# The low halves of the gate weights, made on GpSimd instead of VectorE, in a fused attention and SwiGLU layer

## The diff under test

The function `gate_lo` moves from VectorE's program to GpSimd's, word for word, and its three kinds of call move with it to the same slots: one before the first pair, one for the second gate tile of a pair at the end of the pair's first stage, and one for the first gate tile of the next pair in the pair's third product stage (up and gate of the second tile come last). The semaphore `g_lo` counts as before. The loads, ScalarE's copies and TensorE's order are the same.

```diff
-            def gate_lo(L):
-                dve.wait_ge(g_hi, L + 1)
-                dve.tensor_tensor(gw[L % 4][1][:], gw[L % 4][2][:], r32(gw[L % 4][0][:]), ALU.subtract)\
-                   .then_inc(g_lo, 1)
...
-                    if b == BLOCKS - 1 and s == PS - 3:
-                        gate_lo(0)
...
-                        if i == 3:
-                            gate_lo(4 * pair + 2)
...
-                        if i == 1 and more:
-                            gate_lo(4 * pair + 4)
...
+            def gate_lo(L):
+                pool.wait_ge(g_hi, L + 1)
+                pool.tensor_tensor(gw[L % 4][1][:], gw[L % 4][2][:], r32(gw[L % 4][0][:]), ALU.subtract).then_inc(g_lo, 1)
...
+                    if b == BLOCKS - 1 and s == PS - 3:
+                        gate_lo(0)
...
                         if i == 0:
                             up_lo(4 * pair + 1)
+                        if i == 3:
+                            gate_lo(4 * pair + 2)
...
                     for i in range(4):
                         background(next(slot))
+                        if i == 1 and pair + 1 < PAIRS * BLOCKS:
+                            gate_lo(4 * pair + 4)
                         if p == 1 and b:
                             affine(ln_index(2, b - 1), i)
```

## The program it belongs to

```python
    h = x @ w_in                                       # q | k | v | u
    a_out = _stick_breaking(q, k_all, v_all, start_pos)    # 8 heads of 64
    p_out, new_pool = _pool_mix(u, pool_hist, start_pos, pool_w, pool_scale)
    x1 = _layer_norm(ALPHA * x + mix @ w_out, ln1_g, ln1_b)
    ffn = (jax.nn.silu(x1 @ w_gate) * (x1 @ w_up)) @ w_down
    y = _layer_norm(ALPHA * x1 + ffn, ln2_g, ln2_b)
```

## The kernel as it stood

| | before |
|---|---|
| median of 3 runs | 2800.45 us (2791.95 to 2801.03) |
| the profiled execution: its time, its span | 2792.55 us, 2790.8 us |
| TensorE (PE) busy | 2640.6 us, 95% |
| VectorE (DVE) busy | 1562.6 us, 56% |
| ScalarE (ACT) busy | 1113.2 us, 40% |
| GpSimd (POOL) busy | 1087.8 us, 39% |
| low halves of gate on VectorE (L1687) | 88, median 1217 ns, from 628.3 to 2724.3 us |
| low halves of up on GpSimd (L2050) | 88, mean 2494 ns |

### Its profile

The page is one execution under the profiler, slowest core; times in us unless marked ns, Lnnn a source line. Parts: engine busy times, 40 slices in busy tenths (PEclk is TensorE's granted clock), DMA queues, the critical chain, the costliest instruction groups (busy, mean ns, idle before and its releaser), DMA issues.

```text
span 2790.8 us, 38690 instructions
## 1 busy us (share of the span) xinstructions
PE 2640.6 (95%) x14514; PEld 2256.0 (81%) x14514; DVE 1562.6 (56%) x2123; ACT 1113.2 (40%) x1902; POOL 1087.8 (39%) x949
## 2 busy tenths in 40 slices
PE   8988898998899999999999999989999998999997
PEld 8977798777688897777778978768877896999996
DVE  4466435777332345787664367777776336633335
ACT  3354324565221214655552145554554213222222
POOL 2344225555221215546443145464553213422222
PEclk9999999999997999999999999999999999999999
DMA  6687855674433524344435244344342612322221
GB/s 194 187 237 213 293 171 170 193 223 141 133 91 113 190 78 124 110 121 125 138 89 189 76 121 114 106 124 127 110 110 83 200 61 67 115 91 89 86 84 70
DMA packets 457799, 373.97 MB, mean 134 GB/s; under 512 B 29063, under 2 KB 390911, under 8 KB 457614
## 3 DMA queue, kind: packets, MB, share of 16 engines
q1 hardware_dynamic: 457614, 371.50, 44.4%
HBM read 303.33 MB, written 68.09 MB: 133 GB/s over the span
## 4 chain that ended last, share of the span: by engine, by line
PE 78%; DVE 8%; issue 5%; ACT 4%; DMA 2%; POOL 1%; SPq 1%; DVEq 0%; ACTq 0%; POOLq 0%
PE bank L1207 33%; PE bank L1227 17%; PE bank L1121 8%; PE bank L1061 7%; PE bank L982 4%; PE bank L1027 3%; PE bank L998 3%; DVE left L1617 2%; ACT bank L1316 1%; ACT beta L1315 1%; DVE acc L1727 1%; PE bank L1019 1%; DVE stats L1630 1%; DMA mixT_scratch<-o_lo 1%; DVE later_lad L1787 1%
## 5 line engine op out<-in xcount | busy, mean ns | idle before, releaser
L1207 PE MATMUL bank<-x1T,gw_hi 128*128 128x512 f32 (+1 forms) x3520 | 951.6, 359 | 2.5 <-issue 2.5
L1207 PEld LDWEIGHTS bank<-x1T,gw_hi 128*128 128x128 f32 x3520 | 612.7, 191 | 84.2 <-issue 2.9
L1207 PE MATMUL bank<-x1T,gw_lo 128*128 128x512 f32 (+1 forms) x1760 | 625.7, 356 | 0.0
L2029 POOL TENSOR_TENSOR beta<-beta,left 128x512 f32<-128x512 f32 (+2 forms) x326 | 358.7, 1100 | 475.0 <-DVE left L1617 474.5
L2050 POOL TENSOR_TENSOR gw_lo<-gw_lo_raw,gw_hi 128x1024 fp32r<-128x1024 f32 x88 | 219.5, 2494 | 574.5 <-ACT gw_hi L1363 574.5
L1617 DVE TENSOR_TENSOR_SCAN left<-bank,left,zero_t 128x512 f32<-128x512 f32 (+2 forms) x326 | 364.0, 1117 | 83.9 <-ACT bank L1316 73.4
L1121 PE MATMUL bank<-x1T,gw_hi 128*128 128x256 f32 (+2 forms) x1472 | 362.5, 338 | 17.0 <-POOL gw_lo L2063 14.0
L1306 ACT ACTIVATE aT<-bank 128x512 fp32r<-128x512 f32 (+2 forms) x326 | 173.6, 533 | 506.1 <-PE bank L998 478.5
L1207 PEld LDWEIGHTS bank<-x1T,gw_lo 128*128 128x128 f32 x1760 | 334.6, 190 | 48.8
L1727 DVE TENSOR_TENSOR acc<-bank,acc 128x512 f32<-128x512 f32 x320 | 216.7, 685 | 233.9 <-PE bank L1227 233.7
L1227 PE MATMUL bank<-dw_hi,hT_hi 128*128 128x512 f32 x748 | 306.8, 410 | 37.4 <-DVE acc L1727 22.1
(11 more groups left out here) (168 smaller groups left out, 3883.3 us busy)
## 6 DMA issues: line engine op xcount, KB each, us to landing
gw_lo_raw<-in_w_gate_dram SPq DMA_DIRECT2D x88, 512.0 KB, 4.1
gw_lo_raw<-in_w_up_dram SPq DMA_DIRECT2D x88, 512.0 KB, 4.1
dw_lo_raw<-in_w_down_dram SPq DMA_DIRECT2D x88, 512.0 KB, 4.5
gw_lo_raw<-in_w_in_dram SPq DMA_DIRECT2D x64, 512.0 KB, 4.7
k_st<-kT_scratch SPq DMA_DIRECT2D x160, 128.0 KB, 4.1
v_st<-v_scratch SPq DMA_DIRECT2D x80, 256.0 KB, 4.3
acc<-in_x_prompt_dram SPq DMA_DIRECT2D x32, 512.0 KB, 7.1
q_st<-qT_scratch SPq DMA_DIRECT2D x128, 128.0 KB, 3.9
```

The lines of the kernel that those rows point to most:

```text
L1207: m = pe.matmul(gu_bank(g, n)[:, 0:w], gw[L % 4][a][:, k, :], x1T[x][:, k, first:first + w], start=k == 0 and s == 0, stop=k == KD - 1 and ...
L2029: pool.tensor_tensor(x[:, 0:w], x[:, 0:w], left[n % RL][:, 1:w + 1], ALU.mult).then_inc(a_done, 1)
```

## Measured

New time over old: 1.0063, so slower.

| | before | after |
|---|---|---|
| median time | 2800.45 us (5 runs, 2791.95 to 2804.53) | 2814.3 us (5 runs, 2813.81 to 2819.89) |
| ratio after / before | | 1.0063, 95% interval 1.0044 to 1.0082 |
| span of the profiled execution | 2790.8 us | 2812.2 us (its time 2814.3 us) |
| TensorE busy | 2640.6 us | 2643.8 us |
| VectorE busy | 1562.6 us | 1485.8 us |

The kernel became 0.63% slower: 17.6 us by the ratio, while the two medians are 13.9 us apart. The kernel before scatters (2791.95 to 2804.53 us).

The account below looks back on a forecast made before the run. The prediction took the kernel from 628 us on as bound by TensorE, so only a TensorE wait could move the end. Its terms, -4 + 7 + 1 = +4 us on 2800.45, gave 2804 us, with 2790 to 2824 us for 8 in 10.

Parts of the forecast that it names:

- the likeliest case: Whole kernel: time within 0.3% of 2800.45 us, chance 0.48, against faster 0.17 and slower 0.35.
- GpSimd has the time on average, and after attention the moved work has some 8 us of slack and costs nothing: GpSimd, 39% busy, can hold 88 more subtractions, 211 us; behind attention some 8 us of slack, nothing on the path.
- VectorE freed in front of the down sums gives back 4 us: In front of attention's end, VectorE freed before the down sums may return a quarter of 16.5 us of waits, -4 us.
- GpSimd, already full beside the shifts of the norm, exposes 7 us in three pairs: Second pair of blocks 1 to 3: two more GpSimd subtractions, 4.8 us, half exposed, 3 x 2.4 = +7 us.
- A subtraction on GpSimd slows VectorE beside it, an estimated 1 us: VectorE beside a GpSimd subtraction runs slower (hT_lo 2.25 us against 1.09 us); estimated +1 us reaches TensorE.
- The strongest way to slower: late carries hold up the scan and the next scores, 25 us: Some 25 pairs with attention each expose 1 us of later carry through VectorE's scan to TensorE's scores: 2825 us; slower 0.35.

## Review

### Why the prediction missed the loss, and what caused it

**The main cause.** The change moved 88 subtractions, two for each pair of column tiles. The one for a pair's second gate tile runs on GpSimd at the same moment as hT_lo on VectorE, the low half of the hidden rows, which TensorE needs for its next down products. Both instructions read two operands from SBUF. hT_lo, 0.67 us alone, then ends only 0.55 us after GpSimd's 2.34 us are over, and takes 2.70 us; 19 of 88 took over 2 us, 5 before. TensorE's waits for it grew from 7.9 to 21.6 us. Against 2793.24 us, the median of 21 runs of the kernel before, the whole change lost 21.1 us; with this one kind of subtraction moved alone the kernel lost 13.9 us; with the other kind (the next pair's first gate tile) moved alone, 3.9 us; with all moved and GpSimd made to wait until hT_lo is done it took 2791.62 us, and the loss was gone. The Trainium skill ("SBUF — State Buffer", Who interferes with whom, and Summary: rules for kernel authors) says that a VectorE instruction with two SBUF inputs contends with a GpSimd instruction that reads SBUF, and that the second to issue is fully blocked until the first is done. By that rule hT_lo stands for the rest of GpSimd's subtraction, and the rows agree: 2.34 us of GpSimd's, then 0.55 us. In one place hT_lo stood for two of GpSimd's instructions, as the last section shows. VectorE's aT, which takes one operand from a PSUM bank, stayed at 688 ns in the mean (228 of 128x512) in both kernels.

**What else the collision cost.** The same kind of subtraction held VectorE's norm instruction `acc<-acc,mv,gain`, 1.27 us before and 3.39 us beside it (3.40 us with this kind alone moved), during the down products of pair 22 (pairs counted from 0, 11 to a block of rows), and TensorE waited 2.35 us there for aT instead of 0.23 us. Behind its longer waits TensorE was granted a lower clock: 0.91 in the mean in the down products behind the wait of 2.83 us, 0.92 in those of pair 22, 1.00 in both before. Over the whole kernel its products took 3.2 us longer. With GpSimd held back both stages were at 1.00 again.

**Why here.** ScalarE makes the gate's high half about when VectorE comes to hT_lo, and GpSimd has been idle for it (2.73 us near 1363 us), so it starts at once: the order of the program puts the two beside each other in pair after pair. On VectorE itself the subtraction stood behind hT_lo and could not meet it.

**The forecast** was no change: 2804 us, with 2790 to 2824 us. The measured 2814.3 us lies in the range, on the slower side of its middle; the likeliest case, within 0.3%, did not come. The cause of the loss stood in the sum with 1 us, so that the range held it is luck as far as the mechanism goes. Its steps:

- *GpSimd has the time on average, and after attention the moved work has some 8 us of slack and costs nothing.* It held, though the slack was read for the next pair's first tile alone, the kind of call that proved cheap. From 2467 to 2728 us the kernel after neither gained nor lost (21.3 and 21.2 us behind); GpSimd was 45% busy over the whole span.
- *VectorE freed in front of the down sums gives back 4 us.* A lead of that size came for a time, but not by this way as far as the rows show: the wait for the sums was 11.2 us before and 11.8 us after in the stretch from 900 to 2050 us. With the collision taken out, the kernel ran 3.4 us ahead of before at 1550 us and 5.3 us at 1822 us; that wait, from 628 us on, was 20.6 us against 22.1 us. What gave the lead was not taken apart.
- *GpSimd, already full beside the shifts of the norm, exposes 7 us in three pairs.* Somewhat high. With only the next pair's first tile moved the kernel lost 1.7 us between the down products of pairs 22 and 24 and 2.3 us between those of 31 and 35, and lost 3.9 us in all. With both moved and GpSimd held back it lost 2.8 and 2.7 us there, which used up its lead. The second pair of block 2 and of block 3 lies in each stretch; around that of block 1, pairs 11 to 13, neither lost more than 0.4 us. What held TensorE there was not taken apart.
- *A subtraction on GpSimd slows VectorE beside it, an estimated 1 us.* This is the term that failed. The row for it was in hand, hT_lo at 2.25 us beside a GpSimd subtraction, and it was priced as a rare accident, as it had been before (5 of 88). It was also set against the wrong row: the 1.09 us of the other hT_lo was itself a held one, against a median of 0.69 us, and both ended 0.55 us behind a GpSimd instruction (at 1294.23 and 1310.25 us). The question of which VectorE instruction the new one would stand beside, and who waits for that instruction, was not asked. The waits for hT_lo alone put this term at 11.1 us with the one kind of subtraction moved and at 13.7 us with both.
- *The strongest way to slower: late carries hold up the scan and the next scores, 25 us.* Not the cause. Delaying GpSimd further, until hT_lo was done, made the kernel faster. The time came out towards that case, but in another way.

**What stays open.** The kernel after lost 21.4 us of span. TensorE's waits for hT_lo account for 13.7 us, the wait for aT in pair 22 for 2.1 us, and the longer products at the lower clock for 3.2 us; the remaining 2.4 us were not traced to a place. What it costs that GpSimd comes later to its work shows only where both kinds are moved and GpSimd is held back: that kernel, at 2791.62 us, is 1.6 us below 2793.24 us, within the noise (ratio 0.9987 to 1.0004), with a lead won before pair 22 and lost again by pair 35.

### What to carry to other kernels

When work moves from one engine to another, its place in the old engine's order was also a guarantee that it didn't overlap its neighbours. List the instructions that the moved one will now stand beside, and for each ask whether it reads two operands from SBUF on VectorE and who waits for it. Price a collision at the remaining length of GpSimd's instruction, 2.4 us for the whole of it here, times the pairs in which it meets a critical one, and add the lower clock behind a long wait of TensorE, 1.27 us in the stage measured here. If the meeting is with something critical, one wait that puts GpSimd behind it can cost nothing while the moved work has slack: here it brought the kernel from 2814.3 to 2791.62 us, and made the move worth nothing rather than a loss, since 2791.62 us is no measurable gain on 2793.24 us.

### What was not expected of the hardware

VectorE can be passed over twice. In the kernel after, GpSimd, then VectorE, where hT_lo again is the low half of the hidden rows, 0.67 us when nothing holds it:

```profile
1889.20 1.08 POOL L2018 TENSOR_TENSOR beta<-beta,left 128x512 f32<-128x512 f32 x1
1890.25 2.33 POOL L2039 TENSOR_TENSOR gw_lo<-gw_lo_raw,gw_hi 128x1024 fp32r<-128x1024 f32 x1
```

```profile
1889.36 3.77 DVE L1708 TENSOR_TENSOR hT_lo<-hT_lo_raw,hT_hi 128x512 fp32r<-128x512 f32 x1
```

hT_lo began 0.16 us after beta's product. That ended near 1890.28 us, but GpSimd's next instruction followed it without a gap and hT_lo waited for that one too; it ended at 1893.13 us, 0.55 us after gw_lo's end at 1892.58 us. So beside GpSimd instructions that follow each other closely the price can be more than one of them: here 3.77 us for an instruction of 0.67 us, and the longest single wait of TensorE for hT_lo, 4.11 us:

```profile
1893.18 0.50 PE L1227 MATMUL bank<-dw_hi,hT_hi 128*128 128x512 f32 x1 [4.11 <-DVE hT_lo L1708]
```

It is not always so. In the kernel after, the hT_lo that began at 1044.84 us ended 0.55 us behind the subtraction beside it, though GpSimd's next instruction followed that one without a gap as well. What decides between the two was not tested.
